# Hybrid attention layer on eight cores: half of the output projection of five tiles moved into the attention heads, with rearranged front, turns and seam

## The diff under test

Five parts. (1) Front: the small parameters come in one load at the head of the queue, the weights of the first keys (wch[0]) are asked for one modulation piece earlier and in two halves, and the second eight x tiles wait for the first half only; the forget-logit matmuls and the key means are done in eight pieces each instead of one. (2) Turns: the transposes for the next head stand at slots 6, 9, 14 and 4 instead of 6, 14, 1 and 4, and late modulation pieces at 16 and 18 of one head earlier. (3) Seam: a one-column exponential is put ahead of the heads, and the first late modulation piece is split over slots 0 and 1. (4) Sums put off: where the sums of a slot must wait for the hand-over of bank 6, they come one slot later, with a seventh buffer for the exponentials. (5) For tiles 1, 3, 4, 6 and 7 the MoBA half of the output projection (4 of 8 contraction steps) is done in ten pieces of four 512-column matmuls in bank 7 in heads 9 to 14, each added to x1 by VectorE; "yo" then does the other half for these tiles.

```diff
@@ -157,12 +156,13 @@
     B3 = Alloc(hnT_o, slab_o)
     qt = [sb(B3.take(4096), 2048, BF16) for _ in range(2)]
     kt = [sb(B3.take(4096), 2048, BF16) for _ in range(2)]
-    NPT = 6
-    pt = [sb(B3.take(2048), 1024, BF16) for _ in range(NPT)]
+    NPT = 7
+    pt = [sb(B3.take(2048), 1024, BF16) for _ in range(NPT - 1)]
     oN = sb(B3.take(4096), 2048, BF16).rearrange("p (i d) -> p i d", i=NT)
     assert B3.p <= slab_o
     OT_O = (LIMIT - 8 * T * 2) // 64 * 64
     oT = sb(OT_O, 8 * T, BF16).rearrange("p (k t) -> p k t", k=8)
+    pt.append(sb(t2_o + 3 * 4096, 1024, BF16))
     wlate = [sb(o_, 8 * 512, BF16).rearrange("p (k c) -> p k c", k=8) for o_ in (t2_o, OT_O + 3 * 8192, t2_o + 2 * 8192)]
 
 
...
@@ -253,9 +253,12 @@
     FRONT = [("N", i) for i in range(8)] + [("K", k) for k in range(8)]
     BEFORE = {8: [("N", 8)], 9: [("N", 9)], 10: [("N", 10)], 11: [("N", 11)], 13: [("T", 2, 0)], 14: [("T", 2, 1)],
               15: [("N", 12)], 16: [("N", 13)], 18: [("N", 14)], 19: [("N", 15)], 21: [("T", 3, 0)], 22: [("T", 3, 1)],
-              32: [("FL",)], 35: [("SP",)], 37: [("NG",)], 38: [("CU",)], 40: [("KM",)], 41: [("CD",)]}
+              33: [("FA",)], 36: [("SP",)], 38: [("NG",)], 41: [("CU",)], 42: [("CD",)], 43: [("KC",)]}
+    for q_ in range(8):
+        BEFORE.setdefault(25 + q_, []).append(("FL", q_))
+        BEFORE.setdefault(35 + q_, []).append(("KM", q_))
     for i in range(8, NT):
-        n = mq_unit[i] + 10
+        n = mq_unit[i] + 12
         BEFORE.setdefault(n, []).append(("G1", i))
         BEFORE.setdefault(n + 1, []).append(("G2", i))
     for q_, n in enumerate((74, 77, 83, 86)):
...
@@ -317,26 +320,25 @@
     GRP = (0, 2, 1, 3)
     TJ = {}
     for hg in range(1, 16):
-        for q_, t_ in enumerate((6 - SLOTS, 14 - SLOTS, 1, 4)):
+        for q_, t_ in enumerate((6 - SLOTS, 9 - SLOTS, 14 - SLOTS, 4)):
             TJ[SLOTS * hg + t_] = (hg, q_)
     QK_NEED = {0: 2, 4: 3, 8: 4}
 
-    RJ = {SLOTS * 15 + (6, 9, 11, 14)[r_]: r_ for r_ in range(4)}
+    RJ = {SLOTS * 15 + (6, 9, 12, 14)[r_]: r_ for r_ in range(4)}
     TURNS = NSL
 
 
     EU = {}
-    EFULL = 2
     QUARTER = {2 * q_ + (q_ // 4) * 10: (1 + q_ // 4, q_ % 4) for q_ in range(8)}
     LBUF = [2, 0, 1, 0, 1, 0, 1, 0]
     LCNT = [16, 64, 64, 128, 128, 192, 192, 256]
     ada_done = [1]
     ada_ord = {}
     piece_done = {}
-    head_ = 1
+    head_ = 0
     for p_, (seg_, half_) in list(enumerate(LATE))[1:]:
         for part in (range(2) if seg_ in (2, 5) else (None,)):
-            n = SLOTS * head_ + 9
+            n = SLOTS * head_ + 16
             EU[n], EU[n + 2] = (p_, part, 0), (p_, part, 1)
             ada_done.append(ada_done[-1] + 1)
             ada_ord[(p_, part)] = ada_done[-1]
...
@@ -348,9 +350,16 @@
     assert ada_done[-1] == 11 and not set(EU) & set(TJ)
 
 
-    bank7 = sorted([(n, "T") for n in TJ] + [(n, "E") for n in EU if EU[n][2] == 0] + [(n, "R") for n in RJ])
+    YT = [1, 3, 4, 6, 7]
+    FU = {}
+    for q_, (h_, t0_, t1_) in enumerate([(9, 11, 12), (10, 11, 12), (10, 16, 18), (11, 11, 12), (11, 16, 18), (12, 11, 12), (12, 16, 18), (13, 11, 12), (13, 16, 18), (14, 11, 12)]):
+        FU[SLOTS * h_ + t0_], FU[SLOTS * h_ + t1_] = (q_, 0), (q_, 1)
+    assert len(FU) == 4 * len(YT) and not set(FU) & (set(TJ) | set(RJ) | set(EU))
+
+    bank7 = sorted([(n, "T") for n in TJ] + [(n, "E") for n in EU if EU[n][2] == 0]
+                   + [(n, "F") for n in FU if FU[n][1] == 0] + [(n, "R") for n in RJ])
     before7 = {}
-    seen = {"T": 4, "E": 1, "R": 0}
+    seen = {"T": 4, "E": 1, "F": 0, "R": 0}
     prev = "E"
     for n, kind in bank7:
         before7[n] = (prev, seen[prev])
...
@@ -363,7 +372,7 @@
     WUP_AT = {SLOTS * 12 + 10: 0, SLOTS * 13 + 10: 1, SLOTS * 14 + 10: 2}
 
     WLOAD = {SLOTS * h_ + t_: p_ for p_, (h_, t_) in enumerate(((7, 5), (7, 9), (8, 8), (8, 14), (8, 16), (9, 9), (9, 14), (10, 0)))}
-    XLOAD = {SLOTS * (10 + i // 2) + (5, 13)[i % 2]: i for i in range(8)}
+    XLOAD = {SLOTS * h_ + t_: i for i, (h_, t_) in zip([1, 3, 4, 6, 7, 0, 2, 5], [(9, 5), (10, 5), (10, 13), (11, 5), (11, 13), (12, 5), (12, 13), (13, 5)])}
     XLOAD.update({SLOTS * 14 + 7: 8})
     XLOAD.update({SLOTS * 15 + 4 + 2 * q_: 9 + q_ for q_ in range(6)})
     XLOAD.update({SLOTS * 15 + 15: 15})
...
@@ -449,7 +458,7 @@
     oT_in = [[S(f"oT_in{q_}{c}") for c in range(4)] for q_ in range(2)]
     wout_sb = S("wout_sb")
 
-    yo_ps, x1_sb = S("yo_ps"), S("x1_sb")
+    yo_ps, x1_sb, yp_ps, yp_sb = S("yo_ps"), S("x1_sb"), S("yp_ps"), S("yp_sb")
     row_ps, row_sb, xs_sb, hb_sb = S("row_ps"), S("row_sb"), S("xs_sb"), S("hb_sb")
     h2_in = [S(f"h2_in{i}") for i in range(NT)]
     u_ps, c2_sb, tap_sb, c0_sb = S("u_ps"), S("c2_sb"), S("tap_sb"), S("c0_sb")
...
@@ -457,16 +466,15 @@
 
 
     def sync_program(e):
-        e.dma_start(out=smalls[:, 0:S_FIRST], in_=smalls_d[:, 0:S_FIRST]).then_inc(smalls_in, 16)
+        e.dma_start(out=smalls, in_=smalls_d).then_inc(smalls_in, 16)
         for i in range(8):
             e.dma_start(out=xr[i], in_=x_t[i]).then_inc(x_in[i], 16)
         for j in range(7):
             e.dma_start(out=wada_s[j], in_=wadae_v[:, j]).then_inc(ada_in[j], 16)
         for s_ in range(2):
             e.dma_start(out=wada_s[7][:, s_], in_=wadae_v[:, 7, s_]).then_inc(ada_in[7 + s_], 16)
-        e.dma_start(out=smalls[:, S_FIRST:S_TOT], in_=smalls_d[:, S_FIRST:S_TOT]).then_inc(smallsb_in, 16)
-
-        e.wait_ge(wch_in[0], 16)
+
+        e.wait_ge(wmk_in, 16)
         e.wait_ge(tr_ps, 16)
         for i in range(8, NT):
             e.dma_start(out=xr[i % 8], in_=x_t[i]).then_inc(x_in[i], 16)
...
@@ -586,12 +594,13 @@
                     e.wait_ge(adae_ps, 6)
                     e.memset(MV[:, :, :, 64:65], 1.0).then_inc(pads, 1)
                 elif it[1] == 7:
-                    e.wait_ge(ada_in[7], 16)
-                    e.dma_start(out=wch[0], in_=win_v[:, 0]).then_inc(wch_in[0], 16)
+                    e.wait_ge(ada_in[6], 16)
+                    e.dma_start(out=wch[0][:, 0:4, :], in_=win_v[:, 0, 0:4, :]).then_inc(wmk_in, 16)
+                    e.dma_start(out=wch[0][:, 4:8, :], in_=win_v[:, 0, 4:8, :]).then_inc(wch_in[0], 16)
                     e.wait_ge(adae_ps, 9)
                     e.wait_ge(hD_sb, 8)
                     e.memset(FV[:, :, :, 64:65], 1.0).then_inc(pads, 1)
-                    e.wait_ge(smallsb_in, 16)
+                    e.wait_ge(smalls_in, 16)
                     tables(CSk, NSk, smalls[:, S_MKG:S_MKG + 64])
             elif it[0] == "U":
                 n = it[1]
...
@@ -660,7 +669,7 @@
                 e.wait_ge(p_sb, n + 1)
                 m = WUP_AT[n]
                 if m == 0:
-                    e.wait_ge(ada_ps, piece_done[6])
+                    e.wait_ge(ada_ps, piece_done[7])
                 e.dma_start(out=wupb[m], in_=wup_v[:, m]).then_inc(wup_in[m], 16)
             for p_ in WOUT_AFTER.get(n, ()):
                 e.wait_ge(wout_in[p_ % 2], 16 * (p_ // 2 + 1))
...
@@ -772,6 +781,8 @@
                 wb = WBUF[gname]
                 if n == first_unit[gname]:
                     e.wait_ge(wch_in[wb], WCNT[gname])
+                    if gname == "mk":
+                        e.wait_ge(wmk_in, 16)
                 if gname == "mv" and i % 4 == 0:
                     e.wait_ge(hA_sb, i + 4)
                     e.wait_ge(hD_sb, i + 4)
...
@@ -784,7 +795,7 @@
                 last.then_inc(pj_ps, 1)
             elif it[0] == "FL":
                 e.wait_ge(wfl_in, 16)
-                for i in range(NT):
+                for i in (2 * it[1], 2 * it[1] + 1):
                     for k in range(8):
                         last = mm(pbank(6)[:, i * 8:(i + 1) * 8], hnT[:, k, i * 128:(i + 1) * 128], wfl[:, k, :], k == 0, k == 7)
                 last.then_inc(fl_ps, 1)
...
@@ -793,14 +804,15 @@
                 mm(pbank(7)[:, 0:128], tri_f, zf, True, True)
                 mm(pbank(7)[:, 128:256], ones_f, zf, True, True).then_inc(cum_ps, 1)
             elif it[0] == "KM":
-                e.wait_ge(rope_sb, 16)
-                e.wait_ge(pads, 11)
-                e.wait_ge(fl_sb, 1)
-                for h in range(H):
-                    for n_ in range(7):
-                        for s_ in range(2):
-                            last = mm(pbank(6)[0:64, h * 8 + n_: h * 8 + n_ + 1], MK[:, 2 * n_ + s_, h, 0:64],
-                                      invc[:, 0:1], s_ == 0, s_ == 1)
+                h = it[1]
+                if h == 0:
+                    e.wait_ge(rope_sb, 14)
+                    e.wait_ge(pads, 11)
+                    e.wait_ge(fl_sb, 1)
+                for n_ in range(7):
+                    for s_ in range(2):
+                        last = mm(pbank(6)[0:64, h * 8 + n_: h * 8 + n_ + 1], MK[:, 2 * n_ + s_, h, 0:64],
+                                  invc[:, 0:1], s_ == 0, s_ == 1)
                 last.then_inc(km_ps, 1)
             elif it[0] == "Q":
                 grp = it[1]
...
```

(65 more changed lines are left out.)

## What the kernel has to compute

```python
def hybrid_layer(x, c, ...):                       # per batch element: T = 2048, D = 1024
    mod = silu(c) @ w_ada + b_ada                  # -> sh1, sc1, gt1, sh2, sc2, gt2
    hn = rms_norm(x, g_mix) * (1.0 + sc1) + sh1
    proj = hn @ w_in                               # MoBA q/k/v and FoX q/k/v, 8 heads x 64 each, 8 forget logits
    # MoBA: q/k norm, partial rotary, each query keeps its top 3 past blocks of 256 keys (q . mean k) + its own
    # FoX: q/k norm, softmax with the cumulated log forget gate as bias, causal
    o = concatenate([o_moba, o_fox], axis=-1)      # 512 + 512 columns
    x = x + gt1 * (o @ w_out)
    hn = rms_norm(x, g_ffn) * (1.0 + sc2) + sh2
    u = hn @ w_up                                  # 2 x 2816 columns
    u = sum(conv_w[i] * u_pad[:, i:i + t] for i in range(3)) + conv_b
    a, val = split(u, 2, axis=-1)
    return x + gt2 * ((silu(a) * val) @ w_down)
```

## Where the time went without the edit

| | before |
|---|---|
| time, median of 3 | 1024.38 us (1023.89 to 1024.6) |
| profiled execution | 1025.01 us, span 1023.4 us (slowest core) |
| spans of the eight cores | 1017.0 to 1023.4 us |
| TensorE busy | 962.7 us (94%) |
| VectorE / ScalarE / GpSimd busy | 642.8 / 552.7 / 359.9 us |
| ScalarE's exponentials (L1064) | x272, 251.2 us busy, 1.4 us idle just before them |
| output projection and channel matmuls among others (L698) | x4396, 872.5 us busy |
| granted clock of the eight cores | 0.996 to 0.998 |

### Its profile

How to read it: one execution, slowest core, us unless ns; L and a number is a source line. 1 busy time by engine, 2 the same in 40 slices (tenths; PEclk the granted TensorE clock), 3 DMA queues, 4 the chain that set the end, 5 groups by cost and what they waited for, 6 DMA issues and landing times.

```text
span 1023.4 us, 21517 instructions; the slowest of 8 cores (1017.0 to 1023.4 us)
## 1 busy us (share of the span) xinstructions
PE 962.7 (94%) x7292; PEld 506.6 (50%) x7292; DVE 642.8 (63%) x974; ACT 552.7 (54%) x749; POOL 359.9 (35%) x496
## 2 busy tenths in 40 slices
PE   0689999999999999999999999999999999999998
PEld 0535554444666666666644444444444444444443
DVE  2547436777342333333389899965987469766975
ACT  4457344455999999999744544401544025402530
POOL 0025546733333336422159544410344004310330
PEclk9999999999999999999999999999999999999999
DMA  8985022100654664445723434210432105210226
GB/s 225 326 212 126 2 43 43 36 7 3 86 63 73 95 105 100 108 106 108 183 52 73 103 83 103 42 22 7 111 71 39 21 21 124 42 21 22 62 83 247
DMA packets 55866, 86.93 MB, mean 85 GB/s; under 512 B 36944, under 2 KB 36944, under 8 KB 53840
## 3 DMA queue, kind: packets, MB, share of 16 engines
q1 hardware_dynamic: 47408, 59.32, 20.6%
q0 software_dynamic: 8352, 26.23, 16.3%
HBM read 94.99 MB, written 8.39 MB: 101 GB/s over the span
## 4 chain that ended last, share of the span: by engine, by line
PE 75%; DVE 9%; issue 6%; DMA 5%; ACT 3%; SPq 2%; DVEq 0%; ACTq 0%; POOL 0%; POOLq 0%
PE psum L698 66%; PE psum L915 7%; DVE arena L1377 5%; DMA arena<-w_ada 3%; DVE arena L1098 2%; PE psum L721 2%; SPq L464 1%; DMA arena<-w_in 1%; ACT arena L1064 1%; ACT arena L1032 1%; DVE arena L1308 1%; PE psum L766 1%; DVE arena L1185 1%; DMA arena<-x 1%; SPq L462 1%
## 5 line engine op out<-in xcount | busy, mean ns | idle before, releaser
L698 PE MATMUL psum<-arena 128*128 128x512 bf16 (+8 forms) x4396 | 872.5, 347 | 9.5 <-DVE arena L1098 3.6
L698 PEld LDWEIGHTS psum<-arena 128*128 128x128 bf16 (+3 forms) x4396 | 370.5, 98 | 399.0 <-issue 33.6
L1064 ACT ACTIVATE arena<-psum 128x1024 bf16<-128x1024 f32 x272 | 251.2, 1089 | 1.4 <-PE psum L698 0.5
L1098 DVE TENSOR_TENSOR arena<-psum,arena 128x1024 f32<-128x1024 f32 (+7 forms) x261 | 175.7, 686 | 108.1 <-PE psum L698 91.7
L1377 DVE SCALAR_TENSOR_TENSOR arena<-psum,arena 128x1023 f32<-128x1023 f32 (+1 forms) x176 | 224.4, 1280 | 29.7 <-ACT arena L1090 19.4
L692 POOL TENSOR_TENSOR arena<-arena 128x1024 bf16<-128x1024 f32 x44 | 108.0, 2453 | 302.5 <-ACT arena L1067 244.8
L1090 ACT ACTIVATE arena<-psum,arena 128x1024 f32<-128x1024 f32 x88 | 105.7, 1202 | 77.8 <-PE psum L698 62.8
L915 PEld LDWEIGHTS psum<-arena 128*128 128x128 bf16 x2176 | 95.7, 97 | 60.4 <-issue 21.9
L915 PE MATMUL psum<-arena 128*128 128x65 bf16 x2176 | 110.3, 193 | 13.6 <-DVE arena L1098 10.4
L1089 ACT ACTIVATE arena<-psum 128x2 f32<-128x2 f32 x44 | 7.5, 171 | 184.5 <-PE psum L698 177.0
L1298 DVE COPY arena<-psum 70x1024 bf16<-70x1024 bf16 (+1 forms) x60 | 41.4, 690 | 53.3 <-PE psum L721 51.6
(11 more groups left out here) (95 smaller groups left out, 471.7 us busy)
## 6 DMA issues: line engine op xcount, KB each, us to landing
arena<-x SPq DMA_DIRECT2D x32, 512.0 KB, 6.7
arena<-w_up POOLq DMA_DIRECT2D x22, 512.0 KB, 5.8
arena<-w_down SPq DMA_DIRECT2D x22, 512.0 KB, 4.5
out<-arena SPq DMA_DIRECT2D x15, 512.0 KB, 2.7
arena<-w_ada SPq DMA_DIRECT2D x7, 1024.0 KB, 25.3
arena<-w_ada POOLq DMA_DIRECT2D x28, 256.0 KB, 5.6
arena<-w_in POOLq DMA_DIRECT2D x6, 1024.0 KB, 9.7
arena<-w_out SPq DMA_DIRECT2D x8, 512.0 KB, 4.2
```

Source lines behind the costliest of these rows:

```text
L698: return e.matmul(out, lhsT=lhsT, rhs=rhs, start=start, stop=stop)
L1064: e.activation(out=pt[n % NPT], in_=psum[:, ((n + 2) % 3) * 1024:((n + 2) % 3) * 1024 + 1024], func=AF.Exp).then_inc(p_sb, 1)
L1098: return e.tensor_tensor(out=out, in0=in0, in1=in1, op=op)
```

## Forecast, written ahead of the run

It took the norm chain to bound the output projection and ScalarE the heads. Projection -2.7, heads +0.5, seam -0.9 and front -0.5 summed to -3.6 us: 1020.8 us, between 1016.8 and 1024.4; faster 0.70.

## Timing with the edit

About level: a run takes 0.48% less time than it did.

| | before | after |
|---|---|---|
| median | 1024.26 us (9 runs) | 1020.62 us (9 runs) |
| ratio of the runs, after / before | | 0.9952, 95% interval 0.9938 to 0.9966 |
| profiled execution, span of its slowest core | 1023.4 us | 1017.0 us (execution 1018.53 us) |
| spans of its eight cores, mean | 1020.9 us | 1014.5 us |
| mean granted clock of its cores | 0.996 to 0.998 | 0.992 to 0.997 |

The account below looks back on a forecast made before the run.

Parts of the forecast that it names:

- the pieces of the output projection: Output projection: 40 matmuls moved out take 8.6 us off TensorE, but the norm chain holds it, leaving -2.7 us.
- the heads: Heads: ScalarE sets the pace; two pieces per head (1.73 us) should nearly fit, +0.5 us in sum.
- the seam: Before the first scores: 1.28 us table load pulled ahead, but the modulation piece delays slot 1; -0.9 us.
- the term of the front: Front: ScalarE's 2.91 us wait for x goes, parameters cost 1.8 us, earlier key weights compete; -0.5 us.
- the bound by ScalarE's recorded idle time: Heads: put-off sums and new turns can recover only part of ScalarE's 1.4 us idle.
- the rival of the prediction: Heads 9 to 14: late scores, ScalarE pauses 0.6 us per head; front 3 us later, norm chain returns nothing: 1027.5 us; slower 0.09.
- some 2 us of slack: Output projection: last transposes land at 573.2 us, TensorE asks at 575.0, so the norm chain holds it after some 2 us.

## Afterwards

### Why the prediction was right in its total and wrong in its parts

The prediction was 1020.8 us, 3.6 us below before, and the median came out at 1020.62 us. That the two agree so closely is luck. The median counts the run of 1158.6 us; without it it is 1019.6 us, 4.7 us below before, and the ratio says 4.9 us. The sum hides larger misses in its parts: the pieces of the output projection gave 0.1 us where 2.7 were forecast, the heads gave 2.1 where a loss of 0.5 was, and the largest gain was in no term.

**The main cause of the gain was left out.** The prediction priced the front by its loads alone and said nothing of the thin matmuls. Before, 128 matmuls of 8 columns and 112 of one column ran in two blocks of the projection stage. Behind them the granted clock of TensorE stood at 0.50 (1.2 GHz) for some microseconds, behind both blocks on the profiled core (0.57 in the mean of 120 to 124 us) and behind the second alone on four others, and the matmuls that followed were slow. Cut into eight pieces each and set between full matmuls, they leave the clock at 1.00 throughout, and the stage to the first exponential takes 151.0 to 151.1 us on every core instead of 152.7 to 154.4, 2.7 us less in the mean, of which the seam below has some 0.5. With the blocks put back (and the pieces of the projection left out) it took 154.3 us in the mean, and the kernel's ratio to before rose from 0.9958 to 0.9994: without this part there is hardly a gain. The Trainium skill, "TensorE: Matmul & The Clock Gate", section "Part 1: The HAM clock gate", says that a gate passes half or all of the clock's pulses depending on how busy the array has been; the trace agrees on the two levels in these stretches (0.50 and 1.00), and here it fell to the lower one although its records show it busy. The step that failed: the term of the front held the loads alone, and a granted clock of 0.97 in the window of 80 to 130 us and of 0.98 in that of 130 to 205 us, which the trace of before has, got no term.

**The loads of the front: right cause, small size.** The prediction gave -0.5 us, 2.91 us of ScalarE's wait for x against 1.8 us for the parameters ahead of the stream and the competition of the key weights. The wait went; the front became 1.4 us shorter in the mean and 2.9 us on its slowest core (98.1 to 95.2 us). With the old loads put back in the kernel without pieces, the front was 0.7 us longer in the mean and 2.5 us on the slowest core, where a stretch at half clock had a share in it; the median rose by 0.9 us, which the ratios cannot tell from nothing. The cost side was over-priced: the last step of the modulation chain began at 53.38 us on the profiled core against 53.08 before, 0.3 us later and not 1.8.

**The seam: right in kind, half the size.** The prediction gave -0.9 us for pulling the load of the exponential's table ahead of the first scores. It went there. From the start of the first gate transposes (L821, now L833) to the first exponential, 106.43 us became 102.46 us on the profiled core, of which 16 matmuls of 0.216 us (3.46 us) are only the move of those transposes by two units: 0.5 us is left. No run undid the seam by itself.

**The heads: wrong sign.** Predicted +0.5 us: the put-off sums and turns could give at most ScalarE's recorded idle of 1.4 us, and the pieces would cost something. Measured: 2.1 us less in the mean. With the sums put back in the kernel without pieces the heads take 253.4 us instead of 251.3; with the old turns put back they stay at 251.2 but for one core. So the put-off sums made the gain, and the step that failed is the bound by ScalarE's recorded idle time. ScalarE's busy time of the exponentials itself fell, from 251.2 to 249.8 us. That "fully busy" in the windows hid time lost to late scores is inferred from this; the sign of it was TensorE's wait of some 10 us in sum for VectorE ahead of the sums, where bank 6 is handed over (9.7 us in 33 waits on core 2). The pieces cost 0.1 us (251.4 us with them, 251.3 without, one outlying core left out of each), where the rival of the prediction had 0.6 us per head.

**The output projection: right mechanism, but its gift was taken back.** The prediction said that the norm chain (VectorE's add and scale, GpSimd's two adds, the transposing DMA) would let only 2.7 of the 8.6 us through, some 2 us of slack and the rest by a faster chain. It let 2.1 us through: TensorE starts on the second half of the tokens 67.0 us after the projection's start, on the six cores where the projection starts at full clock; its own matmuls took 69.1 us before. The shares were otherwise: the slack was 0.3 us, as the end of the last transpose on its queue (573.2 us) had been read as its landing (574.7 us), and the chain became 1.6 us shorter; that the light tiles among the first eight let it start earlier is the likely reason, and no run varies them. It sets its own pace from there: GpSimd's half-tile adds follow each other every 1.69 us in the changed kernel, 3.4 us per tile, and VectorE's scaling takes 2.07 us while they run and 1.28 us ahead of them. The Trainium skill, "SBUF — State Buffer", section "Who interferes with whom", says that a VectorE instruction with two SBUF inputs contends with a GpSimd instruction that reads SBUF; these two are of that kind, and the two lengths agree with it. Then the step that the prediction lacked: in the pause of 6.5 us the clock falls to 0.50, and the first 2.8 to 5.8 us of work behind it, by core, run at half speed. With the pause partly filled with 12 matmuls whose results nobody uses, the same 224 matmuls behind it took 48.51 instead of 50.41 us on one core, and the stage 116.97 instead of 118.44 us in the mean. So the pieces bought 2.1 us and the clock took most of it: with the ten pieces taken out the kernel's ratio was 0.9958, with them 0.9952, not to be told apart.

**Why the median moved less than the traces.** The stages add up to -6.3 us in the mean of the cores of the profiled executions, the ratio says -4.9 us, the medians -4.7 us, or -3.6 us with the run of 1158.6 us counted. So the last step from 4.7 to 3.6 us is that one run. The granted clock of the cores shows what lies between the stages and the ratio: in the other five runs above 1018 us the slowest core (in one of them the second slowest) has a mean clock of 0.989 to 0.992, in the three at 1016.8 to 1017.4 us all cores have 0.995 or more. Three things were seen to lower it: the pause before the second half (on every core), short pauses at the end of the last head (two cores in the profile; never on any core with the sums left in place, in two kernels), and single pauses of 0.7 to 1.8 us in the heads with no cause in the profile (one core). That the pause brings the lower clock was tested for the first kind alone. What makes the last kind, and how often it strikes the kernel before, stays open: its trace shows no stretch at 0.50 in the heads, but one of its runs took 1029.7 us. The low clock at the start of the projection, and in the heads of one core, may also explain why the kernel with the sums in place (1019.39 us), 2.1 us slower in its heads, was as fast as one on the same chip with them put off (1019.36 us); this is inferred from the stages, not measured by itself.

### What to carry to other kernels

Read the granted clock window by window before a sum is made: a mean of 0.98 over 75 us hid several microseconds at half speed, worth more than most of the waits. Try thin matmuls in small groups between full ones; here this was the largest part of the gain. Work moved off TensorE ahead of a stage that another chain sets turned into a pause here, and the clock made the kernel pay for it again; either give TensorE other work there, or leave the work where it was. On eight cores look at every core: what helps only the latest ones (here the loads) can shorten the whole kernel, and what slows a single one can take it back.

### What the runs showed of the hardware that was not expected

- Matmuls of 8 columns and of one column, back to back and recorded as busy, were followed by a granted clock of 0.50 on every core, on four of the eight behind the second run alone; the same matmuls in groups of 16 and 14 between runs of 512 columns were not. One such stretch cost a core 1.7 us of the stage, two 3.3 us (152.7 and 154.4 us against 151.06; the seam has a part in both).
- After the same pause of some 6.5 us the clock stayed at 0.50 for 2.8 us of full work on core 6, for 3.8 us on core 1 and for 5.8 us on core 3, so that it cost the cores different amounts, and the slowest of eight pays most.
- On one core a pause of 0.74 us within the one-column matmuls of a late modulation piece was followed, 2 us later, by 6.8 us at 0.50; pauses for VectorE in the heads, of 0.66 and 1.02 us before and of 1.35 us on core 1 after, were not followed by any. The length of the pause alone does not tell which.
